# Weights stored in blocks with contiguous partition rows, one casting DMA per block

**Profile.** How to read it: one execution, slowest core, us unless ns; L and a number is a source line. 1 busy time by engine, 2 the same in 40 slices (tenths; PEclk the granted TensorE clock), 3 DMA queues, 4 the chain that set the end, 5 groups by cost and what they waited for, 6 DMA issues and landing times.

```text
span 3759.7 us, 70480 instructions; the slowest of 8 cores (3714.3 to 3759.7 us)
## 1 busy us (share of the span) xinstructions
PE 2954.3 (79%) x24011; PEld 1553.2 (41%) x24388; DVE 1535.2 (41%) x3778; ACT 1922.2 (51%) x2837; POOL 550.8 (15%) x1095
## 2 busy tenths in 40 slices
PE   2657764586778799988699988798978799887786
PEld 1223321243345455544355543455544455443332
DVE  1333311654532545324444225444225444225764
ACT  1323311232256488763678753677753678753331
POOL 2323320311110100002100002000002101001110
PEclk9778877597876899999899999899999899998997
DMA  9999799453366323226223235223245223224251
GB/s 198 212 175 159 140 194 157 99 179 107 108 212 203 113 97 119 83 91 222 85 87 112 72 135 198 79 88 103 71 141 192 82 85 113 95 88 169 98 199 73
DMA packets 188623, 491.68 MB, mean 131 GB/s; under 512 B 16240, under 2 KB 101232, under 8 KB 164464
## 3 DMA queue, kind: packets, MB, share of 16 engines
q1 hardware_dynamic: 129488, 439.43, 35.8%
q0 software_dynamic: 58784, 47.71, 10.7%
HBM read 468.33 MB, written 88.75 MB: 148 GB/s over the span
## 4 chain that ended last, share of the span: by engine, by line
PE 55%; DVE 12%; issue 12%; DMA 8%; POOL 5%; ACT 4%; SPq 2%; DVEq 1%; ACTq 0%; POOLq 0%
PE B L458 16%; PE S L437 9%; PE B L540 7%; PE B L595 5%; PE S L341 4%; PE B L341 4%; DMA xb<-xs 4%; PE B L347 3%; PE S L347 3%; DMA ring<-Wscr 1%; POOL st L1413 1%; PE S L595 1%; ACT junk L679 1%; POOL st L1411 1%; DVE tb L1276 1%
## 5 line engine op out<-in xcount | busy, mean ns | idle before, releaser
L808 ACT ACTIVATE pTf<-S 128x1024 bf16<-128x1024 f32 (+1 forms) x1328 | 1233.1, 977 | 455.9 <-PE S L437 448.1
L458 PE MATMUL B<-KV,pTf 128*128 128x129 bf16 x10048 | 843.6, 228 | 39.3 <-DVE ov L1125 33.0
L458 PEld LDWEIGHTS B<-KV,pTf 128*128 128x128 bf16 x10048 | 602.9, 100 | 323.8 <-issue 317.8
L437 PE MATMUL S<-qT,KV 64*128 64x256 bf16 (+1 forms) x5312 | 528.7, 280 | 46.6 <-DVE tb L1095 28.7
L540 PE MATMUL B<-h2f,ring 128*128 128x512 bf16 x1578 | 412.6, 386 | 40.5 <-DVE z L1245 25.8
L1411 POOL TENSOR_SCALAR st<-st 128x1 f32<-128x1 f32 x356 | 91.2, 256 | 1759.8 <-DVE ov L1148 1474.3
L437 PEld LDWEIGHTS S<-qT,KV 64*128 64x128 bf16 x5312 | 158.4, 96 | 372.4 <-issue 304.8
L595 PE MATMUL B<-ring,z 128*128 128x512 bf16 x796 | 209.0, 394 | 62.6 <-DMA ring<-Wscr 37.4
L1125 DVE COPY ov<-B 128x258 f32<-128x258 f32 x200 | 76.1, 420 | 428.8 <-PE B L458 428.8
L341 PE MATMUL B<-hT,ring 128*128 128x512 bf16 (+1 forms) x952 | 211.6, 380 | 50.4 <-DMA ring<-Wscr 31.1
L679 ACT ACTIVATE junk<-xb 128x1024 bf16<-128x1024 f32 x82 | 86.6, 1056 | 274.9 <-DMA xb<-xs 235.4
(11 more groups left out here) (187 smaller groups left out, 3386.4 us busy)
## 6 DMA issues: line engine op xcount, KB each, us to landing
ring<-Wscr SPq DMA_DIRECT2D x182, 1024.0 KB, 6.0
KV<-Vscr SPq DMA_DIRECT2D x120, 390.0 KB, 4.0
KV<-Kscr SPq DMA_DIRECT2D x120, 384.0 KB, 3.2
xb<-xs SPq DMA_DIRECT2D x66, 512.0 KB, 9.8
X1scr<-xb SPq DMA_DIRECT2D x24, 512.0 KB, 8.2
xb<-X1scr SPq DMA_DIRECT2D x24, 512.0 KB, 6.8
Wscr<-w_up POOLq DMA_DIRECT2D x22, 512.0 KB, 66.6
Vscr<-KV SPq DMA_DIRECT2D x9, 1040.0 KB, 16.6
```

What stands on the lines that cost most here:

```text
L437: j = e.matmul(out=PB[2 * P + mm][:, kt * Tq:(kt + 1) * Tq], lhsT=K[r, c0 + kt * 128:c0 + kt * 128 + 128], rhs=qT[r, h, a * Tq:(a + 1) * T ...
L458: j = e.matmul(out=PB[4 + s][:, mm * 129:(mm + 1) * 129], lhsT=pT[(a0 + i) % 4][:, mm, kt * Tq + s * 128:kt * Tq + s * 128 + 128], rhs=V, ...
L808: e.activation(out=pT[x % 4][:, :, 0:2 * Tq], in_=S[x % 2][:, :].rearrange("p (m c) -> p m c", m=2)[:, :, 0:2 * Tq], func=AF.Exp, scale=0. ...
```

**Old kernel.**

- time, median of 3 runs: 3795.69 us (3748.79 to 3888.97)
- the profiled execution: its own time, its span: 3761.28 us, 3759.7 us
- PE / ACT / DVE / POOL busy, share of span: 79% / 51% / 41% / 15%
- DMA packets, MB: 188,623, 491.68
- DMA queue q0 (software, issued by GpSimd): 58,784 packets, 47.71 MB, 10.7% of 16 engines' span
- DMA queue q1 (hardware, issued by SyncE): 129,488 packets, 439.43 MB, 35.8%

**Reference program.**

```python
def token_mixers(h, ctx_k, ctx_v, rope, p, lam_init):
    proj = h @ p["w_in"]                       # [1024, 6144]
    u, va, q, k, v, ga, gb = jnp.split(proj, IN_SPLITS, axis=-1)
    a = chunk_gmlp(jax.nn.gelu(u), rmsnorm(jax.nn.gelu(va), p["g_sgu"]), p["w_s"], p["b_s"])
    ...                                        # rope, cached keys and values appended
    o = diff_attention(q, k, v_all, lam)
    b = (rmsnorm(o, p["g_subln"]) * (1.0 - lam_init)).reshape(B, T, D_B)
    merged = jax.nn.sigmoid(ga) * (a @ p["w_a"]) + jax.nn.sigmoid(gb) * (b @ p["w_b"])
    return merged @ p["w_o"], k_own, v

def trunk_layer(x, cond, ctx_k, ctx_v, rope, p, lam_init):
    mod = jax.nn.silu(cond) @ p["w_ada"] + p["b_ada"]
    sh1, sc1, g1, sh2, sc2, g2 = jnp.split(mod[:, None, :], 6, axis=-1)
    h = rmsnorm(x, p["g_pre_mix"]) * (1 + sc1) + sh1
    mix, k_own, v_own = token_mixers(h, ctx_k, ctx_v, rope, p, lam_init)
    x = x + g1 * rmsnorm(mix, p["g_post_mix"])
    h = rmsnorm(x, p["g_pre_ffn"]) * (1 + sc2) + sh2
    return x + g2 * rmsnorm(conv_ffn(h, p), p["g_post_ffn"]), k_own, v_own   # w_up, conv, w_down
```

**Modification.** The host stores w_in, w_a, w_b, w_o, w_up and w_down as 35 float32 blocks of [128, 4096] (`w_t`) and w_ada as 12 such blocks. A partition's row of a block is contiguous in DRAM: 16 KB of float32, where the source rows before were 2 KB (1 KB for w_up). A w_up group was two DMAs and is one.

```diff
+    w_t = din("w_t", [35, 128, 4096])
-    w_ada = din("w_ada", [D, 6 * D])
+    w_ada = din("w_ada", [12, 128, 4096])
...
-        conv_end[conv_sem[k]] = conv_end.get(conv_sem[k], 0) + 16 * len(glist[groups[k][0]][1])
+        conv_end[conv_sem[k]] = conv_end.get(conv_sem[k], 0) + 16
...
         def convert(key):
             gi, nkc, ncols = groups[key]
-            for src, off in glist[gi][1]:
-                e.dma_start(out=Wscr[gi, :, 0:nkc * ncols].rearrange("p (k n) -> p k n", n=ncols)[:, :, off:off + src.shape[1]],
-                            in_=src.rearrange("(k p) n -> p k n", p=128)).then_inc(sem[conv_sem[key]], 16)
+            e.dma_start(out=Wscr[gi, :, 0:nkc * ncols], in_=w_t[gi, :, 0:nkc * ncols]).then_inc(sem[conv_sem[key]], 16)
...
-            e.dma_start(out=adab[g % 4].rearrange("p (k n) -> p k n", n=512),
-                        in_=w_ada[:, g * 512:(g + 1) * 512].rearrange("(k p) n -> p k n", p=128)).then_inc(sem["ad%d" % (g % 4)], 16)
+            e.dma_start(out=adab[g % 4], in_=w_ada[g]).then_inc(sem["ad%d" % (g % 4)], 16)
...
-            e.dma_start(out=ring[g][:, :].rearrange("p (k n) -> p k n", n=512),
-                        in_=glist[groups["in", 4 + g][0]][1][0][0].rearrange("(k p) n -> p k n", p=128)).then_inc(sem["s1w%d" % g], 16)
+            e.dma_start(out=ring[g][:, :], in_=w_t[4 + g]).then_inc(sem["s1w%d" % g], 16)
...
+def _tiled(wm):
+
+    k = wm.shape[0] // 128
+    out = np.zeros((128, 4096), np.float32)
+    out[:, 0:k * wm.shape[1]] = wm.reshape(k, 128, wm.shape[1]).transpose(1, 0, 2).reshape(128, -1)
+    return out
...
+    tiles = [_tiled(w_in0[:, g * 512:(g + 1) * 512]) for g in range(12)]
+    for wm in (wa, wb, wo):
+        tiles += [_tiled(wm[:, g * 512:(g + 1) * 512]) for g in range(2)]
+    tiles += [_tiled(np.concatenate([wu[:, i * 256:(i + 1) * 256], wu[:, DFF + i * 256:DFF + (i + 1) * 256]], axis=1)) for i in range(11)]
+    tiles += [_tiled(wd[q * 1024:(q + 1) * 1024, k * 512:(k + 1) * 512]) for k in range(2) for q in range(3)]
```

More of the change, by code:

```diff
@@ L79, in build_program @@
     gpost = din("gpost", [2, D])
-    w_in = din("w_in", [D, 6 * D])
     gsguF = din("gsguF", [128, 4])
@@ L85, in build_program @@
     gsub = din("gsub", [128])
[L86 to L89, removed]
     convF = din("convF", [128, NFC, 4])
-    w_down = din("w_down", [DFF, D])
     ropeC = din("ropeC", [128, 4096])
@@ L103, in build_program, with add_group @@
     glist = []
-    def add_group(key, srcs, nkc, ncols):
+    def add_group(key, nkc, ncols):
         groups[key] = (len(glist), nkc, ncols)
-        glist.append((key, srcs, nkc, ncols))
+        glist.append(key)
     for g in range(12):
-        add_group(("in", g), [(w_in[:, g * 512:(g + 1) * 512], 0)], 8, 512)
+        add_group(("in", g), 8, 512)
     for g in range(2):
-        add_group(("wa", g), [(w_a[:, g * 512:(g + 1) * 512], 0)], 4, 512)
+        add_group(("wa", g), 4, 512)
     for g in range(2):
-        add_group(("wb", g), [(w_b[:, g * 512:(g + 1) * 512], 0)], 8, 512)
+        add_group(("wb", g), 8, 512)
     for g in range(2):
-        add_group(("wo", g), [(w_o[:, g * 512:(g + 1) * 512], 0)], 8, 512)
+        add_group(("wo", g), 8, 512)
     for i in range(11):
[L118 to L122, removed]
+        add_group(("upp", i), 8, 512)
+    for q in range(6):
+        add_group(("dn", q), 8 if q % 3 < 2 else 6, 512)
     NG = len(glist)
@@ L1892 @@
         w_in0[:, base:base + 1024] = w_in0[:, base + cols]
+    wa, wb, wo, wu, wd = (f(v)[0] for v in (w_a, w_b, w_o, w_up, w_down))
+    tiles = [_tiled(w_in0[:, g * 512:(g + 1) * 512]) for g in range(12)]
[3 more added lines that the diff above has]
+    tiles += [_tiled(wd[q * 1024:(q + 1) * 1024, k * 512:(k + 1) * 512]) for k in range(2) for q in range(3)]
+    wad = f(w_ada)[0]
     C, Sg = _rope_tables()
     shared = {
-        "w_ada": f(w_ada)[0], "b_adaF": _fm(f(b_ada)[0], 48), "b_ada": f(b_ada)[0],
+        "w_t": np.stack(tiles), "w_ada": np.stack([_tiled(wad[:, g * 512:(g + 1) * 512]) for g in range(12)]), "b_adaF": _fm(f(b_ada)[0], 48), "b_ada": f(b_ada)[0],
         "gpreF": np.ascontiguousarray(np.stack([_fm(f(g_pre_mix)[0], 8), _fm(f(g_pre_ffn)[0], 8)], axis=-1)),
         "gpost": np.ascontiguousarray(np.stack([f(g_post_mix)[0], f(g_post_ffn)[0]], axis=0)),
-        "w_in": w_in0,
         "gsguF": _fm(f(g_sgu)[0], 4),
@@ L1903 @@
         "gsub": f(g_subln)[0],
-        "w_a": f(w_a)[0], "w_b": f(w_b)[0], "w_o": f(w_o)[0], "w_up": f(w_up)[0],
         "convF": np.ascontiguousarray(np.concatenate([f(conv_w)[0], f(conv_b)], axis=0).T.reshape(NFC, 128, 4).transpose(1, 0, 2)),
-        "w_down": f(w_down)[0],
         "ident": np.eye(128).astype(ml_dtypes.bfloat16),
```

**Predicted.** The DMA engines were taken to bound the first 700 us. Savings of 40 us in token waits and 60 us behind stage 1, together 100 us from 3,761 to 3,796 us, gave about 3,675 us, range 3,600 to 3,765 us.

**Outcome.** The kernel now needs 2.2% more time.

| | before | after |
|---|---|---|
| time, median | 3777.33 us (3748.79 to 3888.97, 4 runs) | 3837.86 us (3826.73 to 3844.69, 4 runs) |
| ratio after to before, with its 95% interval | | 1.0221 (1.0172 to 1.0270) |
| the profiled execution: its own time, its span | 3761.28 us, 3759.7 us | 3826.73 us, 3824.9 us |
| packets of the casting queue q0, share of 16 engines' span | 58,784, 10.7% | 4,176, 9.2% |

The ratio, like every time under Experiments, leaves out disturbed executions, among them two of before (3,795.69 and 3,888.97 us), so it is not the quotient of the medians.

A forecast was written before the change was run, and what follows sets the result against it.

The forecast's parts named there:

- That the DMA engines bound this part: In the first 700 us, where the change acts, the DMA engines, not PE, limit the kernel; share 1.05 to 1.12 at 500-700 us.
- the estimate: DMA engine time saved in the first 620 us: half to three quarters of at most 112 us.
- the predicted sum: Over the whole kernel: 40 us of ACT's token waits plus 60 us behind stage 1, together 100 us saved.
- That there would be an eighth as many packets, or fewer: Casting queue, first 620 us: blocks cut its packets, 790 bytes each before, to an eighth or fewer.
- That a quarter of the token waits in stage 1 would go: Stage 1: ACT waits 167.1 us for tokens; a quarter of that, 40 us, was taken off.
- That GpSimd's 84.8 us wait inside the conversions would vanish, for 60 us: Behind stage 1: a seemingly full descriptor ring clears; 60 us counted from this wait and the starved stretch 600-700 us.
- The strongest way to a slower kernel: Long casting packets delay short token loads, stores and moves; token waits up by half give about 3,880 us; slower chance 0.06.

**Why the prediction was wrong.**

About 3,675 us were predicted (3,600 to 3,765 us), and the kernel took 3,838 us, 2.2% more than before. The main cause is the turn that two DMA queues take at each engine: the casting queue of GpSimd and the queue of SyncE, which carries all other loads and stores. With the change a casting conversion became packets of 32,768 written bytes, 4.75 us each, and SyncE's packets of 1 KB got through only one for each packet of the casting queue. Behind stage 1 (the keys and values of all latent tokens) SyncE was held for 123.7 us at one store, and TensorE waited 142 us for weights that it had waited 24 us for. Putting short packets (1,024 B) back in the 15 conversions behind stage 1 alone took the time from 1.022 to 1.009 of before, and in all casts to 1.004.

*That the DMA engines bound this part* was right (the page before has them at 9 tenths in slices 1 to 4, 6 and 7 and at 7 tenths in slice 5, where 9 tenths in slices 1 to 6 had been stated). What they save came out just under the estimate: the casting queue's share of the whole span fell from 402 to 352 us of 16 engines (10.7% of 3,759.7, 9.2% of 3,824.9), 50 us, where 56 to 84 us were expected. It is in nobody's wait. The step that failed is that engine time saved is time saved: the predicted sum put at nothing what the long packets do behind stage 1 to the queue that holds the critical path, and that queue had its bytes cut from 14.55 to 0.71 MB between 480 and 620 us.

*That there would be an eighth as many packets, or fewer* held (58,784 became 4,176), but how long one would be was not asked: whole contiguous blocks were merged to packets of 32 KB, four times a row of 8 KB.

*That a quarter of the token waits in stage 1 would go* (40 us) came close in its size, 167.1 to 128.1 us, but the late start ate it: the first load of cached keys took 47.5 us instead of 19.9 us, beside casting loads in 8 KB packets, and stage 1 ended 2 us later than before. With short packets at the start and behind stage 1, but not within it, the cached keys came in 19 us again, and SyncE was then held for 35 us beside the long conversions of stage 1; with short packets there too, the same stores took 5 us to issue.

*That GpSimd's 84.8 us wait inside the conversions would vanish, for 60 us*, was half right. It vanished, but no run shows time that was won by it. With all casts in short packets GpSimd was not held either, and the first attention still came 181.8 us after the end of stage 1, where it had come after 170.9 us: TensorE then waited 51 us instead of 30 us for weights, and 48.5 us instead of 39.1 us until VectorE had filled KV.

*The strongest way to a slower kernel*, long casting packets that hold an engine longer per turn, was the mechanism itself. It was given 0.06, and priced on the token loads, whose waits got shorter. The place to price it was the stretch where the casting queue is never empty. There the sum could be made: packets of SyncE's queue ahead of the first weights, 152 an engine (an estimate from the transfers' shapes), times one casting packet, at most until the conversions have drained (some 140 us). With the median packets of that stretch (0.06, 0.10, 0.51, 1.17 and 4.75 us) it gives 9, 15 and 78 us for the first three and the limit of 140 us for the last two; TensorE waited 24 us for the first weights with 512 B written a packet, 32 us with 1,024 B, 88 us with 4,096 B, 138 us with 8,192 B and 142 us with 32,768 B. So it fits where the casting packets are long and is 10 to 17 us short elsewhere. It was made after the fact, but for 4,096 B, where 70 to 100 us were forecast before that run. It prices the first weights alone: with 4,096 B that wait fell by 54 us, but TensorE waited another 35 us for a later load, and the kernel still took 1.019 of before.

That the engines alternate is what the counts show: 562 packets of each queue from 500 to 600 us, while SyncE is held, and from 480 to 620 us 786 casting packets beside 771 of SyncE's with the change, 2,054 beside 2,202 with 8,192 B a packet, 3,418 beside 3,415 with 4,096 B. The Trainium skill says the same in "DMA: Bandwidth & Descriptors", section "Queues, rings and completion order": an engine goes round the queues that have work, a whole packet at a time. The trace agrees. The Trainium skill, in "DMA: Bandwidth & Descriptors", section "SWDGE vs HWDGE vs iDMA", calls a packet of at most 4,096 B preferable; the packets recorded here wrote 32,768 B, so this kernel's casts did not keep to it.

Holding the number of queued conversions at two changed nothing (1.018, a wait of 143 us), so it is not the amount in front. What stays open is the last 0.4% with all packets short, which sits in those 181.8 us.

**What to carry to other kernels.**

Where two DMA queues share the engines, price a longer packet by the other queue: packets that it has on the critical path, times the packet that it must let pass at each turn, up to the time that the other side's work lasts. That is a price for the first load to come through; later loads can wait again. Engine time saved by longer runs is worth nothing if the queue that the compute engines wait for gets fewer bytes through. A bulk transfer beside loads that are waited for is best left in short packets: behind stage 1, packets of 1,024 written bytes left the kernel at 1.009 of before, and packets of 4,096 and 8,192 B at 1.019 and 1.017, although the weight loads that they delayed have packets of 8,192 B themselves. A source and a destination that are contiguous as a whole may be merged into packets far longer than a row: read the packet count, not the shapes.

**What the runs showed of the hardware.**

Longer packets were hardly cheaper per byte from DRAM to DRAM behind stage 1: in the run with short packets there, 32 packets of 1,024 B took 32 x 146 ns = 4.7 us by the mean of the DMA records, and one of 32,768 B took 4.6 us with the change. Into on-chip buffers they were: among the packets that started in the first 62 us, one of 8,192 B took 813 ns with the change, and eight of 1,024 B took 8 x 121 = 968 ns before.

GpSimd issued a casting DMA of a block in 0.54 us by the median, where one of 1,024 rows (of w_in) took 0.84 us, and was never held; with the short rows before it stood 40.2 and 44.2 us at a time. With 1,024 B a packet and one DMA a block it was not held either.
